# GpSimd's weight remainder: one subtraction of 1,024 columns against two of 512

### What is the reference?

```python
...
        q = (xb @ w_q).reshape(PEER_BLOCK, PEER_HEADS, 2, PEER_HALF)
...
        u = expert_u[eidx]
        act = jax.nn.gelu(jnp.einsum('thkd,td->thk', u, xb))
        vv = expert_v[eidx]
        return jnp.einsum('thk,thkd->td', (gate * act).astype(vv.dtype), vv)
...
```

### Which lines change?

The one subtraction over the whole slab becomes two, over the first and the last 512 columns of each partition. Only the second raises the semaphore, so TensorE and the loads are told of the slab once, when all of it is done. Both waits stay ahead of the first.

```diff
@@ -1760,8 +1760,10 @@
                 if not first:
 
                     pool.wait_ge(slab_done, q * 4 + (r - 1))
-                pool.tensor_tensor(w_lo[r % 2][:], raw[r][:], w_hi[r % 2][:].bitcast(F32), ALU.subtract).then_inc(
-                    lo_done, 1)
+                for c in (slice(0, KC // 2), slice(KC // 2, KC)):
+                    last = pool.tensor_tensor(w_lo[r % 2][:, c], raw[r][:, c], w_hi[r % 2][:, c].bitcast(F32),
+                                              ALU.subtract)
+                last.then_inc(lo_done, 1)
```

### Where does the old version spend its time?

One profiled execution on the slowest core, in us unless ns is written; L12 is line 12 of the kernel. 1 busy time (PEld: TensorE's weight loads), 2 busy tenths in 40 slices (PEclk: granted clock), 3 DMA queues, 4 the chain that ended last, 5 costly groups with the idle time before them and its releaser, 6 DMA issues.

```text
span 4594.8 us, 90484 instructions
## 1 busy us (share of the span) xinstructions
PE 4307.3 (94%) x34011; PEld 4127.9 (90%) x34011; DVE 2126.8 (46%) x5586; ACT 1457.8 (32%) x1945; POOL 1933.5 (42%) x940
## 2 busy tenths in 40 slices
PE   8899999999998999999885999999999988999998
PEld 7898999999998999998842578999999988999998
DVE  2332578777762222222565322777777762222221
ACT  2222343443432222222211332344443432222221
POOL 3333333333336666665510013333333345566664
PEclk9999999999999999999996999999999999999999
DMA  3222344444456656552152322344444456555552
GB/s 120 69 71 77 112 168 144 160 154 147 165 175 198 199 170 195 174 166 80 65 157 79 103 63 72 121 169 143 161 156 145 171 174 206 170 163 170 189 163 79
DMA packets 344464, 650.68 MB, mean 142 GB/s; under 512 B 20968, under 2 KB 189672, under 8 KB 335208
## 3 DMA queue, kind: packets, MB, share of 16 engines
q1 hardware_dynamic: 163440, 491.89, 31.5%
q10 hardware_dynamic: 180144, 152.81, 11.1%
q0 software_dynamic: 656, 2.94, 0.2%
HBM read 506.80 MB, written 140.76 MB: 141 GB/s over the span
## 4 chain that ended last, share of the span: by engine, by line
PE 88%; DVE 4%; ACT 3%; issue 3%; POOL 1%; DMA 1%; ACTq 0%; SPq 0%; POOLq 0%; DVEq 0%
PE acc L474 74%; PE misc L595 5%; PE misc L783 1%; PE acc L797 1%; PE misc L612 1%; DVE hot_gate L1436 1%; ACT w_hi L878 1%; PE misc L820 1%; PE misc L485 1%; PE misc L725 1%; PE acc L809 1%; DVE passed L1599 1%; POOL y_lo L1804 1%; DVE sq L1278 0%; POOL w_lo L1763 0%
## 5 line engine op out<-in xcount | busy, mean ns | idle before, releaser
L1763 POOL TENSOR_TENSOR w_lo<-raw,w_hi 128x1024 fp32r<-128x1024 f32 x620 | 1536.3, 2478 | 2515.0 <-ACT w_hi L878 2515.0
L474 PE MATMUL acc<-h_hi,w_hi 128*128 128x260 f32 x7616 | 1561.9, 286 | 95.0 <-DVE h_lo L1281 29.9
L474 PE MATMUL acc<-h_hi,w_lo 128*128 128x260 f32 x7616 | 1539.3, 284 | 0.0
L474 PE MATMUL acc<-h_lo,w_hi 128*128 128x260 f32 x7616 | 1536.3, 283 | 0.0
L474 PEld LDWEIGHTS acc<-h_hi,w_hi 128*128 128x128 f32 x7616 | 1179.3, 190 | 113.6 <-issue 87.5
L474 PEld LDWEIGHTS acc<-h_hi,w_lo 128*128 128x128 f32 x7616 | 1179.6, 189 | 0.0
L474 PEld LDWEIGHTS acc<-h_lo,w_hi 128*128 128x128 f32 x7616 | 1179.4, 189 | 0.0
L878 ACT ACTIVATE w_hi<-raw 128x1024 fp32r<-128x1024 f32 x620 | 657.2, 1060 | 1411.2 <-PE acc L474 1364.6
L1487 DVE TENSOR_TENSOR x<-x,acc 128x520 f32<-128x520 f32 x256 | 178.2, 696 | 1191.7 <-PE acc L474 1191.7
L1436 DVE TENSOR_SCALAR hot_gate<-iota,idxT,gateT 128x128 f32<-128x128 f32 x1040 | 593.2, 570 | 0.0
L474 PE MATMUL acc<-y_hi,w_hi 128*128 128x260 f32 x2048 | 422.4, 288 | 59.5 <-POOL y_lo L1804 16.4
(11 more groups left out here) (252 smaller groups left out, 3034.1 us busy)
## 6 DMA issues: line engine op xcount, KB each, us to landing
raw<-slabs_in SPq DMA_DIRECT2D x620, 512.0 KB, 3.4
gate_d<-gout SPq DMA_DIRECT2D x66, 1024.0 KB, 4.6
act_d<-gelu SPq DMA_DIRECT2D x256, 260.0 KB, 2.1
abuf<-act_d ACTq DMA_DIRECT2D x32, 2080.0 KB, 10.3
gbuf<-gate_d ACTq DMA_DIRECT2D x30, 2112.0 KB, 19.0
unit<-cv_in SPq DMA_DIRECT2D x128, 128.0 KB, 2.1
unit<-ck_in SPq DMA_DIRECT2D x64, 160.0 KB, 3.2
unit<-ck_in ACTq DMA_DIRECT2D x64, 160.0 KB, 3.2
```

Of the source, the lines that this page charges most:

```text
L474: last = pe.matmul(acc[:, par, half, 0:HT], w[:, c, :], m(c)[:, half * HT:(half + 1) * HT], start=start and c == 0 and w is w_hi[r] and m ...
L1763: pool.tensor_tensor(w_lo[r % 2][:], raw[r][:], w_hi[r % 2][:].bitcast(F32), ALU.subtract).then_inc(lo_done, 1)
```

### How fast was the old version?

| | |
|---|---|
| median of 3 runs | 4600.23 us (4599.12 to 4603.12) |
| profiled execution | 4596.72 us, span 4594.8 us |
| TensorE matmul busy | 4307.3 us, 94% |
| VectorE busy | 2126.8 us, 46% |
| GpSimd busy | 1933.5 us, 42%, 940 instructions |
| ScalarE busy | 1457.8 us, 32% |
| mean granted TensorE clock | 0.972 |
| chain that ended last, line 474 on TensorE | 74% |

### Did it help?

The kernel needs nearly the same time, 0.47% more.

The changed kernel takes 4621.45 us (median of 6 runs, 4618.49 to 4624.17), the kernel before in the same runs 4599.14 us: 22 us slower, ratio 1.0047 with a 95% interval of 1.0034 to 1.0060. That is above the predicted range.

A forecast was written before the change was run, and what follows sets the result against it. The prediction took TensorE to bound the kernel, with GpSimd's added 80 to 125 us almost all off the path; ten places of 0.2 us made 2 us in all, and it forecast 4602 us, between 4597 and 4609.

The forecast's parts named there:

- TensorE bounds the kernel, and the y stage (each layer's last) hides the price.: TensorE busy 94% of the span; in the y stage remainders come 2.2 us early and GpSimd idles 2.05 us per 5.74.
- In the other stages GpSimd has less to do: Stages other than y: GpSimd has less work, so only changes of stage can reach the end.
- The price of 0.2 us: Per slab on GpSimd: two halves at most about 2.61 us against 2.4 undisturbed; 80 to 125 us more busy time.
- Ten places of 0.2 us: Changes of stage, where TensorE waits for a remainder or the activations' remainder, plus a few after normalizations: 2 us in all.
- The strongest way to slower: Where TensorE already waits, VectorE holds each half as long as a whole: 14.0 us doubles, 4614 us; slower by over 0.2%: 6%.
- TensorE's four listed waits for a remainder: At changes of stage, TensorE waits four times for GpSimd's remainder, 14.0 us in all.

### Why was the prediction wrong?

The forecast was no change that can be measured, 4602 us; the kernel took 4621.45 against 4599.14. The cause is that the gap between the two halves of GpSimd's remainder (`w_lo` of a slab) lets a waiting product of VectorE (2.28 us, line 1415 of the expert selection) in ahead of the second half, at eight places where the remainder has little time to spare. With halves in the 12 slabs beside each of the ten selections alone (120 of 620 slabs) the kernel took 4619.35 us; with whole slabs there and halves everywhere else 4597.71, and the kernel before beside both 4598.93.

- **TensorE bounds the kernel, and the y stage (each layer's last) hides the price.** Right. A pair of halves takes 0.1 to 0.2 us more than the whole there, about as forecast, and GpSimd's idle time before it shrinks from about 2.0 to 1.9 us. GpSimd's busy time grows by 115.8 us (80 to 125 were forecast).
- **"In the other stages GpSimd has less to do", so they hide the 0.2 us a slab too.** This is the step that failed. How much an engine has to do in a stage does not say how early its result is, nor who else holds it up. Beside VectorE's expert selection a remainder was 1.4 us early before the change (done at 1331.16, TensorE began the slab at 1332.56). The price of 0.2 us fits into that; the 2.03 us that the second half stood behind VectorE's product do not. The pair took 4.56 us there instead of 2.53, and TensorE idled 0.87 us.
- **The price of 0.2 us was taken from undisturbed instructions.** At that place the product ran 4.42 and 4.33 us before, beside a remainder, and takes 2.28 otherwise: these are two instructions of which one stands until the other is through. With a whole slab VectorE paid for that, off the path. Cut in two, GpSimd pays too: a pair of halves, priced at 2.61 us at most, takes 2.53 undisturbed but 2.71 in the mean. The trace before had the other order as well: in the first block of layer 0 the product came 0.06 us ahead, and the whole remainder took 4.48 us. With the product replaced by a one-input reduction of the same length, the kernel in halves took 4592.34 us and the one with whole slabs 4593.33: no cost that shows. The Trainium skill, SBUF — State Buffer, section "Who interferes with whom", says that an instruction of VectorE with two inputs from SBUF contends with one of GpSimd that reads SBUF, that the shared pair of ports is an exclusive lock and the order of issue decides who blocks, and that `tensor_reduce` never contends on trn2. These rows agree: 4.42 us for a product that came second, 4.48 for a whole remainder that did, 2.54 for the pair of halves beside a reduction.
- **Ten places of 0.2 us.** The sum named the changes of stage and missed eight ends of a selection. At seven of them the loss is 2.83 us: 1.02 and 0.33 more of waiting, and 1.48 lost while TensorE runs at half its clock behind two waits (0.87 and 2.13 us). At the eighth the clock had fallen before the change too, and 1.4 us is lost. About half the loss is thus the clock, and no wait lists it.
- **The strongest way to slower**, each half held up by VectorE as long as a whole one was, doubling TensorE's four listed waits for a remainder of 14.0 us in all, 4614 us: VectorE was the right neighbour, given 6% with the other ways to slower, but the sum came from the wrong places. The four waits had been counted by the profile's name for them. At the end of a selection TensorE already waited 1.90 us for a remainder, under the name of ScalarE's `w_hi`; there 1.90 became 2.13, and 0.87 us came new a slab earlier.

### What carries over to other kernels?

GpSimd's subtraction and VectorE's two-input product did not run beside each other here, so each was also a hold on the other engine. Cutting such an instruction in two, with nobody told of the first half, bought nothing and gave the other engine a place to step in, for the full length of its own instruction. Look in the profile for instructions that take twice their usual time beside each other; here they showed who held whom, and the edit to one changed who went first. Look for slack place by place, where the result is taken up, and not by an engine's busy share in the stage, and check by the program which of two results that end close together a wait was for.

### What did the runs show of the hardware?

VectorE gained from the cut: its product fell from 3832 to 2654 ns in the mean and its busy time from 2126.8 to 2094.1 us, in a kernel that became slower:

```profile
L1415 DVE TENSOR_TENSOR hot<-hot,keyf 128x2048 f32<-128x2048 f32 x16 | 61.3, 3832 | 0.5
```

```profile
L1415 DVE TENSOR_TENSOR hot<-hot,keyf 128x2048 f32<-128x2048 f32 x16 | 42.5, 2654 | 0.5
```

(before, then after). TensorE's clock fell to half behind waits of 0.87 and 2.13 us with one slab between them, at all eight places of the changed kernel and of the one with halves beside the selection alone. Behind a single wait of 1.9 to 2.0 us it stayed at full at seven of the eight places before and fell at one; with whole slabs beside the selection and halves elsewhere it fell at two of the eight. In the first block of layer 0, behind waits of 0.79 and 0.96 us with one slab between, it stayed at full in both kernels.
